# A chunked recurrence: GpSimd prepares the shifted inputs one step ahead, and TensorE's program is written out without its loop

## The edit

GpSimd's `rkv` and `kk0` leave the head of the step. A function `ahead` makes them for tile i+2 in the middle of step i, between `b` and `Kh`, and they get a semaphore of their own. A call of it before the first step makes those of tile 0. ScalarE and VectorE wait for the new semaphore instead of GpSimd's. GpSimd's loop gets one pass fewer, with steps 13 and 14 written out, since step 14 has no tile ahead. TensorE's program has no loop any more: all steps are written out with constant waits. ScalarE, VectorE and SyncE keep their loops.

```diff
-PREP = ... "rkv", "kk0", "rsk", "ex", "b", ...
+PREP = ... "rsk", "ex", "b", ...
-POOL_EV = ["rkv", "kk0", "rsk", "ex", "b", "Kh", "Rh", "rk", "T_init", "rsy", "bv", "out"]
+AHEAD_EV = ["rkv", "kk0"]
+POOL_EV = ["rsk", "ex", "b", "Kh", "Rh", "rk", "T_init", "rsy", "bv", "out"]
...
+            def ahead(i, s, j):
+                pool.wait_ge(z_in[s], ((i + 2) // 2 if isinstance(i, int) else j + 2 - s) * 64 + 64)
+                pool.tensor_tensor(rkv[s][:], rkv[s][:], z[s][:], ALU.subtract)
+                pool.drain()
+                pool.tensor_tensor(rkv[s][:], rkv[s][:], mu[:], ALU.mult)
+                pool.drain()
+                AHEAD.in_order("rkv")
+                pool.tensor_tensor(rkv[s][:], rkv[s][:], z[s][:], ALU.add).then_inc(AHEAD.sem, 1)
+                pool.drain()
+                AHEAD.in_order("kk0")
+                pool.tensor_tensor(kk0[:], rkv[s][:, RW:2 * RW], k_k[:], ALU.mult).then_inc(AHEAD.sem, 1)
...
-                if real:
-                    pool.wait_ge(z_in[n], nth(i + 1, j, 1) * 64 + 64)
-                    pool.tensor_tensor(rkv[n][:], rkv[n][:], z[n][:], ALU.subtract)
-                    pool.drain()
-                    pool.tensor_tensor(rkv[n][:], rkv[n][:], mu[:], ALU.mult)
-                    pool.drain()
-                ev("rkv", mul(rkv[n][:], rkv[n][:], z[n][:], ALU.add))
-                pool.drain()
-                ev("kk0", mul(kk0[:], rkv[n][:, RW:2 * RW], k_k[:]))
...
                 ev("b", mul(bb[:], kkn[:], a[n][:]))
+                if not isinstance(i, int) or i < TILES - 2:
+                    ahead(i, s, j)
...
-            steps(pool, step)
+            ahead(-2, 0, None)
+            step(-1, 1, {"prep"}, None)
+            step(0, 0, {"main", "prep"}, None)
+            with pool.Fori(0, (TILES - 2) // 2 - 1) as j:
+                step(j * 2 + 1, 1, {"main", "tail", "prep"}, j)
+                step(j * 2 + 2, 0, {"main", "tail", "prep"}, j)
+            step(TILES - 3, 1, {"main", "tail", "prep"}, None)
+            step(TILES - 2, 0, {"main", "tail", "prep"}, None)
+            step(TILES - 1, 1, {"main", "tail"}, None)
+            step(TILES, 0, {"tail"}, None)
...
-            steps(pe, step)
+            step(-1, 1, {"prep"}, None)
+            step(0, 0, {"main", "prep"}, None)
+            for i in range(1, TILES - 1):
+                step(i, i % 2, {"main", "tail", "prep"}, None)
+            step(TILES - 1, 1, {"main", "tail"}, None)
+            step(TILES, 0, {"tail"}, None)
```

More of the change, by code:

```diff
@@ L1011 @@
 TAIL = ("Wa", "Wb", "MN0", "MN1", "RT0", "RT1", "Y0", "S0", "S1", "Ya", "Yb", "sqy", "s1", "yc", "s2", "yn", "ysum", "rsy", "out")
-PREP = PREP_JOBS + ("P", "cumsb", "Pex", "sqk", "vcopy", "kp", "ssk", "kkn", "Ah", "Bh", "bon", "T_init", "rkv", "kk0", "rsk", "ex", "b", "Kh", "Rh", "rk", "bv")
+PREP = PREP_JOBS + ("P", "cumsb", "Pex", "sqk", "vcopy", "kp", "ssk", "kkn", "Ah", "Bh", "bon", "T_init", "rsk", "ex", "b", "Kh", "Rh", "rk", "bv")
 ACT_EV = ["P", "cumsb", "Tr0a", "Tr0b", "Wa", "X1a", "X1b", "Wb", "sqk", "Tr1a", "Tr1b", "Pex", "X2a", "X2b", "Y0", "Tr2a", "Tr2b",
@@ L1060, in phase_rwkv @@
         DV = Events(sem("C_dve"), DVE_EV); PO = Events(sem("C_pool"), POOL_EV)
+        AHEAD = Events(sem("C_ahead"), AHEAD_EV)
         block = ctx.enter_context(nc.Block())
@@ L1286, in step @@
                 w_("b")
-                ev("sqk", lambda: nc.scalar.activation(sq[:], kk0[:], ACT.Square), (PO, "kk0"))
+                ev("sqk", lambda: nc.scalar.activation(sq[:], kk0[:], ACT.Square), (AHEAD, "kk0"))
                 tr(1, "a")
@@ L1305, in step @@
                 x_(4, "b")
-                ev("vcopy", lambda: nc.scalar.copy(V[n][:], rkv[n][:, 2 * RW:3 * RW]), (PO, "rkv"), (PE, "Y0"))
+                ev("vcopy", lambda: nc.scalar.copy(V[n][:], rkv[n][:, 2 * RW:3 * RW]), (AHEAD, "rkv"), (PE, "Y0"))
                 def t_(p):
@@ L1378, in step @@
                 if "prep" in what:
-                    dve.wait_ge(PO.sem, PO.value("kk0", i))
+                    dve.wait_ge(AHEAD.sem, AHEAD.value("kk0", i))
                     dve.wait_ge(z_in[n], nth(i + 1, j, 1) * 64 + 64)
```

## The computation

```python
def token_shift(z):
    return jnp.pad(z, ((0, 0), (1, 0), (0, 0)))[:, :-1]
...
    r = zr + (token_shift(zr) - zr) * mu_rkv[0]
    k = zk + (token_shift(zk) - zk) * mu_rkv[1]
    v = zv + (token_shift(zv) - zv) * mu_rkv[2]
...
    kk = k * k_k.reshape(H, N).astype(f32)
    kk = kk * lax.rsqrt(jnp.maximum(jnp.sum(kk * kk, axis=-1, keepdims=True), 1e-24))
    k = k * (1.0 + (a - 1.0) * k_a.reshape(H, N).astype(f32))
    y = rwkv7_scan(r, decay, k, v, -kk, kk * a)
...
# rwkv7_scan: S <- S diag(w) + (S a) b^T + v k^T; y = S r, for each of 2048 tokens
```

## Where the time went without the edit

| | |
|---|---|
| profiled execution | 3570.77 us |
| its span | 3568.9 us |
| TensorE matmul busy | 3111.6 us, 87% |
| VectorE busy | 2019.4 us, 57% |
| ScalarE busy | 1596.5 us, 45% |
| GpSimd busy | 879.0 us, 25% |
| r, k and v of the tiles (GpSimd, first of three operations), first and last start | 1270.0 and 1893.4 us |

### One profiled run, no edit

One profiled execution on the slowest core, in us unless ns is written; L12 is line 12 of the kernel. 1 busy time (PEld: TensorE's weight loads), 2 busy tenths in 40 slices (PEclk: granted clock), 3 DMA queues, 4 the chain that ended last, 5 costly groups with the idle time before them and its releaser, 6 DMA issues. The chain is left out here.

```text
span 3568.9 us, 76160 instructions
## 1 busy us (share of the span) xinstructions
PE 3111.6 (87%) x27464; PEld 2515.2 (70%) x27464; DVE 2019.4 (57%) x2950; ACT 1596.5 (45%) x2656; POOL 879.0 (25%) x1064
## 2 busy tenths in 40 slices
PE   7999999988898848888888599569899999996899
PEld 5776878865666637777778488457777777774687
DVE  4333761017777724444444233668788788885555
ACT  3332211007777723333333111057777777775332
POOL 1001320002141366766674100000000000000343
PEclk9999999999999969999999799679999999998899
DMA  5444357444000031211110466536877866773343
GB/s 166 171 171 156 127 179 251 142 132 107 7 16 7 12 125 44 80 63 62 62 62 15 138 215 214 200 110 244 316 284 262 338 258 248 294 264 138 127 147 118
DMA packets 230272, 541.77 MB, mean 152 GB/s; under 512 B 26208, under 2 KB 62176, under 8 KB 221824
## 3 DMA queue, kind: packets, MB, share of 16 engines
q1 hardware_dynamic: 211696, 471.48, 37.5%
q0 software_dynamic: 11552, 41.95, 3.2%
q10 hardware_dynamic: 6768, 24.64, 1.7%
HBM read 408.52 MB, written 129.51 MB: 151 GB/s over the span
## 5 line engine op out<-in xcount | busy, mean ns | idle before, releaser
L559 PE MATMUL p_z<-w_in_part,hn_split 128*128 128x512 f32 x2304 | 538.7, 394 | 8.7 <-DVE w_in_part L388 4.5
L559 PEld LDWEIGHTS p_z<-w_in_part,hn_split 128*128 128x128 f32 x2304 | 435.3, 190 | 100.1 <-DMA hn_split<-s_hT 5.0
L1670 DVE TENSOR_TENSOR e_w_part<-w_gate_up_sb,e_w_part 128x1024 fp32r<-128x1024 f32 x380 | 441.1, 1220 | 105.2 <-ACT e_w_part L1665 105.2
L1665 ACT CAST e_w_part<-w_gate_up_sb 128x1024 fp32r x380 | 372.3, 1046 | 134.0 <-PE pe_y L2420 71.0
L2408 PE MATMUL pe_gate<-e_w_part,e_xT 128*128 128x512 f32 x1128 | 288.6, 414 | 32.8 <-DVE e_w_part L1670 32.8
L2408 PE MATMUL pe_up<-e_w_part,e_xT 128*128 128x512 f32 x1128 | 274.8, 399 | 16.7 <-DVE e_w_part L1670 16.6
L2420 PE MATMUL pe_y<-e_w_part,e_hT 128*128 128x512 f32 x1128 | 277.2, 402 | 7.3 <-DVE e_w_part L1670 7.3
L2408 PEld LDWEIGHTS pe_gate<-e_w_part,e_xT 128*128 128x128 f32 x1128 | 219.1, 198 | 84.7 <-DVE e_w_part L1670 24.4
L2408 PEld LDWEIGHTS pe_up<-e_w_part,e_xT 128*128 128x128 f32 x1128 | 208.8, 188 | 81.2 <-DVE e_w_part L1670 33.1
L2420 PEld LDWEIGHTS pe_y<-e_w_part,e_hT 128*128 128x128 f32 x1128 | 210.4, 190 | 55.1 <-DVE e_w_part L1670 7.7
L1670 DVE TENSOR_TENSOR e_w_part<-w_down_sb,e_w_part 128x1024 fp32r<-128x1024 f32 x188 | 223.5, 1222 | 21.7 <-ACT e_w_part L1665 19.1
(11 more groups left out here) (422 smaller groups left out, 5946.9 us busy)
## 6 DMA issues: line engine op xcount, KB each, us to landing
w_gate_up_sb<-in_w_gate_dram SPq DMA_DIRECT2D x32, 2048.0 KB, 15.1
w_gate_up_sb<-in_w_up_dram SPq DMA_DIRECT2D x32, 2048.0 KB, 19.8
w_down_sb<-in_w_down_dram SPq DMA_DIRECT2D x32, 2048.0 KB, 9.8
hn_split<-s_hT SPq DMA_DIRECT2D x48, 1024.0 KB, 5.1
s_y<-e_y ACTq DMA_DIRECT2D x47, 512.0 KB, 7.2
s_hT<-hn_split SPq DMA_DIRECT2D x16, 1024.0 KB, 6.5
s_y<-d_zeros SPq DMA_DIRECT2D x16, 1024.0 KB, 6.6
s_zr<-z_stage SPq DMA_DIRECT2D x48, 256.0 KB, 2.0
```

Source lines behind the costliest of these rows:

```text
L559: last = nc.tensor.matmul(bank, hs[m % 3][:, a, k, :].bitcast(F32R), w_part(c, b)[:, k, :].bitcast(F32R), start=(k == 0 and a == b == 0), ...
L1665: return nc.scalar.copy(high, src)
L1670: return nc.vector.tensor_tensor(low, src, high, ALU.subtract)
```

## A guess before measuring

The prediction took the recurrence, sixteen tiles in lockstep on four engines, as where the change acts. It summed 3566.6 - 25.3 (loop) + 10.6 (start) = 3551.9 us, predicting 3552 us, range 3534 to 3568.

## Measured

The kernel now needs 0.71% more time.

The changed kernel takes 3594.02 us (median of four runs, 3588.99 to 3594.26), where the kernel before takes 3566.62 us beside it: a ratio of 1.0071, with a 95% interval of 1.0059 to 1.0084. It is 27.4 us slower, and 3552 us was forecast.

A forecast was written before the change was run, and what follows sets the result against it.

The forecast's parts named there:

- The loop on TensorE: TensorE's loop in the recurrence: one entry and six returns at 3.61 us each, about 25.3 us, lost by a straight program.
- The fear that the gaps would come back elsewhere: In TensorE's written-out program: straight code stalls for instructions as often as the loop did, part of the 3583 us case.
- The block eats the 1.35 us again: GpSimd's 12.0 us between b and Kh cancels VectorE's saved 1.35 us key wait; the last T update stays near 1591.2.
- The start: First preparation: nothing hides the extra block, Kh, Rh and first transposes come 12.0 us later, perhaps 1.4 returned; costs 10.6 us once.
- The way to slower that was named: Straight TensorE code stalls like the loop, GpSimd's later Kh, Rh, rsy add 0.4 us a step: about 3583 us; slower 0.10.

## Review

### Why the prediction was wrong

The forecast was 3552 us, and the kernel took 3594.02 us. The main cause is that GpSimd's wide operations, moved under VectorE's work on the state, and VectorE's operations with two operands in SBUF hold each other up. With the wide operations replaced by fills of the same length that read nothing, the recurrence took 729.1 us instead of 764.4 us, and a step 40.89 us instead of 43.46 us. Fifteen steps of 2.6 us are 39 us. They reach the time through TensorE: for the same 14284 matmuls of these steps it waited 118.0 us instead of 93.7 us, and was busy 533.9 us instead of 519.7 us at a granted clock of 0.94 instead of 0.96.

- **The loop on TensorE, forecast at -25.3 us as seven steps that are each 3.61 us too long: right in the sum, in part by luck.** With TensorE's program written out and nothing else changed, the recurrence took 24.8 us less (736.0 to 711.2 us), and the kernel 3539.37 us beside 3569.45 us. The trace before has six waits of 3.2 to 3.8 us at the head of a step, one for each return, and none as long at the entry. The seven long steps fell from 44.2 to 41.4 us on average, which is 19.8 us. The other 5 us came mostly behind the last update of T, where 320 matmuls took 11.0 instead of 15.5 us at a higher granted clock; the forecast had no such term. The fear that the gaps would come back elsewhere was half true: one of mostly 1.3 to 2.8 us came up in most steps while the next tile's inputs were loading. It was not on the path. With an eighth of the load bytes most of these gaps went and the steps stayed as long.
- **"The block eats the 1.35 us again, and ordinary steps stay near 40.8 us": this step failed.** The forecast took 12.0 us of GpSimd work, put it between b and Kh, followed the queue to `rsy` and the last update of T, and found that it just fits. For the queue alone that was right: with fills in its place a step took 40.89 us, as with GpSimd's old order (40.87 us). What was missing was a term for VectorE's work beside it, put at nothing without a reason. The forecast let VectorE's operations keep their durations, 0.55 and 0.68 us. With GpSimd reading at the same time the two products of the state took 1.69 us on average, those of Ah and Bh 1.76 and 1.75 us. The updates of T behind them came later, and TensorE waited, 1.8 to 2.1 us at one place in most steps, and its granted clock fell. The forecast had no term for that either; beside the fills the higher clock was 14.3 of the 38.6 us by which the fifteen steps got shorter. GpSimd's own `kk0`, `Kh` and `Rh` also grew, from 1.27 to about 1.6 us.
- **The start, forecast at +10.6 us: right in kind, too small.** The first last update of T came 14.3 us later than with TensorE written out alone (80.5 against 66.2 us). With the first block moved behind `bv` 9.4 of these came back; the rest was not tried apart.
- **The new sum**, from the traces: -24.8 for the loop, +14.3 for the start and +39 for the steps make +28.5 us. The recurrence measured +28.4 us. The three terms are differences of the same traces, so that they close is no test of them. The kernel's +27.4 us is a difference of medians; the two traced executions differ by 23.5 us, as the one after was 4.9 us shorter outside the recurrence.
- **The way to slower that was named** had straight TensorE code stalling as often as the loop, and each step 0.4 us longer. The new order alone, with the loop kept, took 3630.12 us, 61 us over the kernel before: TensorE's code was never the cost.

The kernel before already showed the effect. VectorE's `kkn` product of 512 columns took 1.60 us on average there, next to 0.68 us for the like products, and in the step read for the forecast it started while GpSimd's `ex` (c_cum) was running. VectorE's line and GpSimd's:

```profile
1568.78 1.60 DVE L1396 TENSOR_TENSOR c_kkn<-c_kk,c_rsk 128x512 f32<-128x512 f32 x1
...
1568.56 1.27 POOL L1177 TENSOR_TENSOR c_cum<-c_cum,c_sig 128x512 f32<-128x512 f32 x1
```

VectorE's line was not read as a price.

The Trainium skill, "SBUF — State Buffer", section "Who interferes with whom", says that GpSimd has only VectorE's second pair of SBUF ports, that a VectorE instruction with two SBUF inputs contends with a GpSimd instruction that reads SBUF but not with one that only writes it, and that whoever comes second is blocked until the other's instruction has ended. The traces agree: the state's product took 1.69 us beside reads and 0.43 us beside fills, the sum that reads PSUM 0.42 us and a reduction 0.68 us beside reads, and in one step of the kernel after the two products of the state ended 0.28 and 0.29 us behind GpSimd's first and second wide operation. With GpSimd's operations cut in thirds GpSimd waited as well, 12.6 us for the nine pieces instead of 10.3 us for the three.

The Trainium skill, "Runtime: NRT & Kernel Launch", section "Instruction fetch mechanics", says that code is fetched in blocks of 16 KiB, and that a taken branch whose target lies outside the two blocks at hand has to wait until the target's block is fetched. The traces agree: in the kernel after the instruction queue moved 3.00 MB in 183 packets, 16.4 KB each, and in the kernel before the head of every second step, behind the branch, waited 3.2 to 3.8 us, and written out it waits no more.

### What to carry to other kernels

Before elementwise work is moved on GpSimd, look at what VectorE does in the stretch where it will land: operations with two SBUF operands there will grow or will make GpSimd's grow, and free time in both queues does not help. Cutting the GpSimd operations in three did not help here (3594.72 us against 3594.02 us): part of the wait went over to GpSimd. Work that only writes, or a stretch in which VectorE reads PSUM or reduces, was nearly free of it. Waits that reach TensorE may cost its clock too, so compare its busy time for the same matmuls and the granted clock, and not its gaps alone. A loop on a busy TensorE can be priced roughly by the gap at its head, and two changes that come together are best timed apart: here one was worth -30 us and the other +61 us.

### What the runs showed that was not expected

- A written-out TensorE program has its waits for instructions too, but in another place: under full loads 14 gaps of 1.2 us or more (25.3 us) between 1290 and 1970 us, under an eighth of the load bytes 4 (6.5 us). That these gaps are fetches of instructions kept back by the loads is the likely reading; the runs show only that they go with the bytes.
- The loop costs more under the new order: written out, the recurrence is 37.4 us shorter there (801.8 to 764.4 us) and 24.8 us with the old order. The traces show where it lies: with the loop TensorE is idle for 137.9 us in the fifteen steps (118.0 us written out) and busy for 547.4 us (533.9 us) with the same matmuls, at a granted clock of 0.90 instead of 0.94. Why the loop and the new order bring the clock down together was not tried.
- A single-operand VectorE operation of 8 columns, the scaling of the mean, also grew, from 0.17 to 0.90 us on average, and stayed at 0.77 us beside the fills. Unlike the state's product it found no relief there. In all twelve steps of that trace between 1400 and 1900 us it ended 0.02 to 0.05 us behind the fill that was running, so it is held until GpSimd's instruction has ended, by a write as well as by a read. With GpSimd's operations in pieces of 512 columns it took 0.27 us.
